# Gates of a three-branch block moved to later attention units, and a norm's weight row spread by matmuls with ones

## The edit

In `STEPS`, the gates and the product of A leave the end of unit 3 for units 5, 6 and 7; the gates of C go from units 6 and 8 to 8 and 9, and the first gate of B from unit 9 to 10. The norm's weight row is loaded to one partition, split, and spread to 128 partitions by matmuls of ones with its two parts, into two PSUM banks. The first tile's normalisation reads it there; VectorE then copies it to SBUF for the others. Only the first tile's statistics now stand ahead of the list; two slot loads go ahead of the second tile of x, and that tile's transposes stand inside the first value projection, ahead of its last slot.

```diff
-    s = [("ht", 0), ("ht", 1), ("stat", 2), ("v", A, 0), ("stat", 3), ...
+    s = [("start",), ("ht", 0), ("stat", 1), ("ht", 1), ("stat", 2), ("v", A, 0), ("stat", 3), ...
...
-    within = {6: gate(C, 0), 8: gate(C, 1), 9: gate(B, 0)}
+    within = {5: gate(A, 0), 6: gate(A, 1), 7: branch_products(A), 8: gate(C, 0), 9: gate(C, 1), 10: gate(B, 0)}
...
-            s += [("v", C, 2), ("sub_scale",), ("v", C, 3)] + first + [("v", C, 4), ("v", C, 5)]
-            s += [("ot", A)] + second + [("v", C, 6), ("v", C, 7)] + branch_products(A)
+            s += [("v", C, 2), ("sub_scale",), ("v", C, 3), ("v", C, 4), ("v", C, 5), ("ot", A), ("v", C, 6), ("v", C, 7)]
...
-    STATS_AHEAD = 2
+    STATS_AHEAD = 1
...
             load_x(0)
+            load(0)
+            load(1)
             load_x(1)
-            for n in range(4):
-                load(n)
+            load(2)
+            load(3)
...
+            nc.gpsimd.memset(ones_row[:, :].bitcast(F32), 1.0).then_inc(pool_made, 1)
...
-            act.dma_start(gain_mix[:, :], norm_mix_g.to_broadcast([P, D])).then_inc(gain_loaded, 16)
+            act.dma_start(gain_row[:, :], norm_mix_g).then_inc(gain_loaded, 16)
...
+            act.wait_ge(gain_loaded, 16)
+            nc.scalar.activation(gain_row_hi[:, :], gain_row[:, :], ACT.Copy).then_inc(gain_high, 1)
...
-                dve.wait_ge(gain_loaded, 16)
-                nc.vector.scalar_tensor_tensor(out=x_all[:, t, :], in0=x_all[:, t, :], scalar=rstd[:, col], in1=gain_mix[:, :],
+                if t:
+                    dve.wait_ge(gain_copied, 2)
+                else:
+                    dve.wait_ge(gain_spread, 2)
+                nc.vector.scalar_tensor_tensor(out=x_all[:, t, :], in0=x_all[:, t, :], scalar=rstd[:, col],
+                                               in1=gain_mix[:, :] if t else ps[:, 2 * HALF:4 * HALF],
...
+            dve.wait_ge(gain_high, 1)
+            nc.vector.tensor_tensor(gain_row_lo[:, :], gain_row[:, :], gain_row_hi[:, :].bitcast(F32), ALU.subtract).then_inc(gain_split, 1)
+            take_mean(0)
+            normalise(0)
+            for h in range(2):
+                nc.vector.tensor_copy(gain_mix[:, h * HALF:(h + 1) * HALF], bank(2 + h)).then_inc(gain_copied, 1)
...
+            for h in range(2):
+                cols = slice(h * HALF, (h + 1) * HALF)
+                nc.tensor.matmul(bank(2 + h), ones_row[:, :], gain_row_hi[:, cols], start=True, stop=False)
+                nc.tensor.matmul(bank(2 + h), ones_row[:, :], gain_row_lo[:, cols], start=False, stop=True).then_inc(gain_spread, 1)
...
-                    for j in range(2):
-                        turn(step + (j,), [x_all[:, t, (4 * j + k) * P:(4 * j + k + 1) * P] for k in range(4)])
+                    if step[1] != 1:
+                        turn_x(step[1])
...
+                        if step == ("v", A, 0) and j == 3:
+                            turn_x(1)
```

More of the change, by code:

```diff
@@ L88, in make_steps @@
 def make_steps():
-    s = [("ht", 0), ("ht", 1), ("stat", 2), ("v", A, 0), ("stat", 3), ("v", A, 1), ("ht", 2), ("ht", 3), ("stat", 4), ("v", A, 2)]
+    s = [("start",), ("ht", 0), ("stat", 1), ("ht", 1), ("stat", 2), ("v", A, 0), ("stat", 3), ("v", A, 1), ("ht", 2), ("ht", 3), ("stat", 4), ("v", A, 2)]
     s += [("cuts", 0), ("ht", 4), ("stat", 5), ("cuts", 1), ("v", A, 3)]
@@ L127, in make_steps @@
         if u == 3:
-            first, second = gate(A, 0), gate(A, 1)
             s += [("q", C, j) for j in range(4)] + [("pv", 3, 0), ("v", C, 0), ("tq", C), ("sub_sq",), ("v", C, 1), ("sub_root",)]
-            s += [("v", C, 2), ("sub_scale",), ("v", C, 3)] + first + [("v", C, 4), ("v", C, 5)]
-            s += [("ot", A)] + second + [("v", C, 6), ("v", C, 7)] + branch_products(A)
+            s += [("v", C, 2), ("sub_scale",), ("v", C, 3), ("v", C, 4), ("v", C, 5), ("ot", A), ("v", C, 6), ("v", C, 7)]
         if u == 7:
@@ L224 @@
 HIGHS_AFTER = (
[L225 to L232, removed]
@@ L233 @@
-    (("th", 5), 6), (("th", 6), 1), (("gu", 7, 3), 5), (("th", 7), 3), (("gu", 8, 3), 3), (("th", 8), 2), (("gu", 9, 3), 4), (("th", 9), 1),
-    (("gu", 10, 3), 1),
+    (("start",), 2), (("ht", 0), 1), (("stat", 1), 1), (("v", A, 5), 1), (("ht", 7), 1), (("v", A, 6), 1), (("v", A, 7), 1), (("forget", 1), 2),
+    (("f_log",), 1), (("ke", 1, 1), 1), (("t", 0, 0), 2), (("pv", 0, 0), 2), (("t", 1, 0), 2), (("t", 2, 0), 1), (("t", 3, 0), 2), (("v", C, 0), 1),
+    (("sub_root",), 2), (("v", C, 2), 1), (("v", C, 7), 1), (("t", 4, 0), 1), (("t", 4, 1), 1), (("gate", 0, 3), 4), (("t", 5, 0), 3),
@@ new lines @@
+    (("gate", 1, 3), 1), (("t", 6, 1), 2), (("pv", 6, 1), 3), (("sc", 7), 2), (("t", 7, 0), 2), (("t", 7, 1), 2), (("q", B, 3), 1), (("v", B, 3), 1),
+    (("tq", B), 3), (("v", B, 7), 2), (("t", 8, 0), 1), (("t", 8, 1), 1), (("pv", 8, 0), 1), (("pv", 8, 1), 2), (("ke", 10, 1), 1), (("t", 9, 1), 1),
+    (("pv", 9, 0), 2), (("t", 10, 0), 1), (("t", 10, 1), 2), (("pv", 10, 0), 1), (("pv", 10, 1), 2), (("gate", 3, 3), 1), (("t", 11, 1), 2),
+    (("ot", B), 6), (("mt", 0), 4), (("mt", 1), 6), (("ht2", 0), 2), (("ht2", 1), 1), (("th", 0), 5), (("th", 1), 3), (("gu", 2, 3), 4),
@@ L235 @@
+    (("th", 2), 3), (("gu", 3, 3), 4), (("th", 3), 3), (("gu", 4, 3), 2), (("th", 4), 4), (("gu", 5, 3), 2), (("gu", 6, 3), 5), (("th", 6), 3),
+    (("gu", 7, 3), 2), (("th", 7), 4), (("gu", 8, 3), 2), (("th", 8), 1), (("gu", 9, 3), 6), (("th", 9), 1), (("gu", 10, 3), 1),
 )
 LOWS_AFTER = (
-    (("ht", 0), 2), (("ht", 1), 2), (("ht", 7), 1), (("v", A, 6), 1), (("forget", 0), 1), (("forget", 1), 3), (("f_abs",), 1), (("t", 0, 0), 1),
-    (("pv", 1, 0), 1), (("t", 2, 0), 2), (("pv", 2, 0), 2), (("ke", 4, 1), 1), (("t", 3, 0), 2), (("pv", 3, 0), 1), (("v", C, 0), 1),
@@ L239 @@
[L239 to L242, removed]
@@ L243 @@
-    (("t", 11, 1), 1), (("ot", B), 4), (("br", B, 0, 1), 1), (("mt", 0), 1), (("out", 0, 0), 2), (("mt", 1), 3), (("out", 0, 3), 1), (("ht2", 0), 2),
[3 rows of a table removed]
+    (("start",), 1), (("ht", 0), 2), (("stat", 1), 1), (("v", A, 7), 1), (("forget", 0), 3), (("forget", 1), 1), (("f_abs",), 2), (("t", 0, 0), 1),
+    (("pv", 1, 0), 1), (("t", 2, 0), 2), (("pv", 2, 0), 2), (("ke", 4, 1), 1), (("t", 3, 0), 2), (("pv", 3, 0), 1), (("sub_scale",), 2),
+    (("v", C, 3), 1), (("ot", A), 1), (("sc", 4), 1), (("pv", 4, 0), 1), (("ke", 6, 0), 1), (("norm", 5), 2), (("t", 5, 1), 2), (("ke", 7, 0), 3),
@@ new lines @@
+    (("norm", 6), 1), (("t", 6, 1), 2), (("norm", 7), 3), (("t", 7, 0), 1), (("t", 7, 1), 3), (("v", B, 4), 5), (("v", B, 6), 2), (("v", B, 7), 1),
+    (("t", 8, 0), 1), (("pv", 8, 0), 1), (("pv", 8, 1), 1), (("norm", 9), 1), (("t", 9, 0), 3), (("pv", 9, 0), 1), (("norm", 10), 2),
+    (("t", 10, 0), 1), (("t", 10, 1), 1), (("norm", 11), 2), (("br", C, 0, 1), 1), (("t", 11, 1), 1), (("pv", 11, 0), 1), (("ot", B), 4),
+    (("br", B, 0, 1), 1), (("mt", 0), 1), (("br", B, 1, 1), 1), (("out", 0, 0), 1), (("mt", 1), 3), (("out", 0, 3), 1), (("ht2", 0), 1),
[3 rows of a table added]
@@ L329, in build @@
     gain_mix, junk = at("gain_mix", [P, D], F32, pt_at), at("square_out", [P, D], F32, pt_at + D * 4)
+    gain_row, gain_row_hi = at("gain_row", [1, D], F32, v_at), at("gain_row_hi", [1, D], F32R, v_at + D * 4)
+    gain_row_lo = at("gain_row_lo", [1, D], F32R, v_at + 2 * D * 4)
     f0, f1 = at("forget_0", [C_HEADS, T], F32, pt_at), at("forget_1", [C_HEADS, T], F32, pt_at + T * 4)
@@ L342, in build @@
     ident_r, causal_r = at("ident_r", [P, P], F32R, place(P * 4)), at("causal_r", [P, P], F32R, place(P * 4))
-    causal = at("causal", [P, P], F32, tmp_at)
+    causal, ones_row = at("causal", [P, P], F32, tmp_at), at("ones_row", [1, P], F32R, tmp_at + P * 4)
     o_low = at("o_low", [P, 2, P], F32, place(2 * P * 4))
@@ L402, in build @@
     b_cuts = [(0, 512), (512, B_VEC + 1)]
-    STATS_AHEAD = 2
+    STATS_AHEAD = 1
     SMALLS = 7
-    POOL_CONSTS = 2
+    POOL_CONSTS = 3
     with ExitStack() as ctx:
@@ L415, in build @@
         x_loaded = [sem(f"x_loaded{t}") for t in range(TT)]
+        gain_high, gain_split, gain_spread, gain_copied = (sem(n) for n in ("gain_high", "gain_split", "gain_spread", "gain_copied"))
         ident_loaded, gain_loaded, tables_loaded, small_loaded, end_loaded = (
@@ L721, in _ @@
                         act.wait_ge(small_loaded, 16 * SMALLS)
-                        act.wait_ge(pool_made, 2)
+                        act.wait_ge(pool_made, 3)
                         nc.scalar.activation(wf_both[:, :, 0:C_HEADS], wf[:, :, :], ACT.Copy).then_inc(wf_high, 1)
@@ L943, in reciprocal_sum @@
                 nc.vector.reciprocal(rinv[:, col], rowsum[:, col]).then_inc(rinv_ready, 1)
-            for t in range(STATS_AHEAD):
-                take_mean(t)
-                normalise(t)
+            dve.wait_ge(gain_high, 1)
[4 more added lines that the diff above has]
+                nc.vector.tensor_copy(gain_mix[:, h * HALF:(h + 1) * HALF], bank(2 + h)).then_inc(gain_copied, 1)
```

(16 more changed lines are left out.)

## The computation

```python
h = _rmsnorm(x, norm_mix_g[l])
proj = h @ w_in[l]
a_q, a_k, a_v, b_q, b_k, b_v, c_q, c_k, c_v, c_f, gates = jnp.split(proj, splits, axis=-1)
...
g = jax.nn.sigmoid(gates.astype(jnp.float32)).astype(x.dtype).reshape(b_, s_, N_BRANCH, D_MODEL)
merged = (g[:, :, 0] * (o_a @ w_br_a[l])
          + g[:, :, 1] * (o_b @ w_br_b[l])
          + g[:, :, 2] * (o_c @ w_br_c[l]))
x = x + merged @ w_out[l]
h = _rmsnorm(x, norm_ffn_g[l])
gt, up = jnp.split(h @ w_gate_up[l], 2, axis=-1)
x = x + (jax.nn.silu(gt) * up) @ w_down[l]
return _rmsnorm(x, final_norm_g)
```

## Baseline

| what | number |
|---|---|
| time, median of 3 | 545.79 us (545.17 to 546.23) |
| the profiled execution, time and span | 544.11 us, 542.3 us |
| spans of the eight cores | 535.1 to 542.3 us |
| TensorE busy | 494.8 us (91%) |
| VectorE busy | 379.5 us (70%) |
| ScalarE busy | 294.2 us (54%) |
| low part of a slot on VectorE (L916) | 146 times, 1240 ns |
| high part of a slot on ScalarE (L635) | 146 times, 1054 ns |
| load of a slot, issue to landing | 146 times, 6.7 us |
| load of a tile of x, issue to landing | 8 times, 10.6 us |
| load of the norm's weight row to all partitions | 512.0 KB, 8.8 us |

### Profiler output for the unedited kernel

One profiled execution on the slowest core, in us unless ns is written; L12 is line 12 of the kernel. 1 busy time (PEld: TensorE's weight loads), 2 busy tenths in 40 slices (PEclk: granted clock), 3 DMA queues, 4 the chain that ended last, 5 costly groups with the idle time before them and its releaser, 6 DMA issues.

```text
span 542.3 us, 6569 instructions; the slowest of 8 cores (535.1 to 542.3 us)
## 1 busy us (share of the span) xinstructions
PE 494.8 (91%) x2385; PEld 404.5 (75%) x2385; DVE 379.5 (70%) x587; ACT 294.2 (54%) x453; POOL 26.0 (5%) x22
## 2 busy tenths in 40 slices
PE   0999999989999999989998999999776999999994
PEld 0777868767787888868787888899765766887883
DVE  1866535976577634327878875487889989988895
ACT  3646337355644713424655733365748778676873
POOL 0000001011100000000000020002500000000000
PEclk9999999999999999989999999999989999999998
DMA  8990037122117032393236370297349999999991
GB/s 211 251 309 9 1 105 244 39 81 77 49 60 243 0 91 81 140 302 124 76 118 228 130 237 1 111 283 220 114 130 337 306 315 312 315 333 343 318 316 40
DMA packets 27831, 94.90 MB, mean 175 GB/s; under 512 B 4380, under 2 KB 4764, under 8 KB 27288
## 3 DMA queue, kind: packets, MB, share of 16 engines
q1 hardware_dynamic: 25232, 84.90, 48.0%
q10 hardware_dynamic: 2568, 9.58, 5.9%
HBM read 93.87 MB, written 0.60 MB: 174 GB/s over the span
## 4 chain that ended last, share of the span: by engine, by line
PE 74%; DVE 14%; ACT 4%; DMA 4%; issue 3%; ACTq 0%; DVEq 0%
PE ps L1192 21%; PE ps L1194 21%; PE ps L1193 20%; PE ps L1237 4%; DVE w_lo L916 3%; DMA w_raw<-in_weights 2%; PE ps L1366 2%; DVE probs L1049 2%; DMA x_all<-in_x 2%; DVE k_stack L1031 1%; DVE k_stack L1030 1%; ACT probs L783 1%; PE ps L1336 1%; PE ps L1337 1%; DVE probs L1064 1%
## 5 line engine op out<-in xcount | busy, mean ns | idle before, releaser
L916 DVE TENSOR_TENSOR w_lo<-w_raw,w_hi 128x1024 fp32r<-128x1024 f32 x146 | 175.7, 1240 | 25.7 <-ACT w_hi L635 24.0
L635 ACT ACTIVATE w_hi<-w_raw 128x1024 fp32r<-128x1024 f32 x146 | 149.2, 1054 | 31.3 <-DMA w_raw<-in_weights 31.0
L1192 PE MATMUL ps<-w_hi,h_hi 128*128 128x512 f32 x328 | 131.9, 402 | 0.6 <-DVE k_stack L1031 0.4
L1193 PE MATMUL ps<-w_lo,h_hi 128*128 128x512 f32 x328 | 129.3, 394 | 0.0
L1194 PE MATMUL ps<-w_hi,h_lo 128*128 128x512 f32 x328 | 129.3, 394 | 0.0
L1192 PE MATMUL ps<-h_hi,w_hi 128*128 128x512 f32 (+2 forms) x192 | 72.2, 376 | 5.0 <-DVE k_stack L1031 2.8
L1192 PEld LDWEIGHTS ps<-w_hi,h_hi 128*128 128x128 f32 x328 | 62.4, 190 | 14.6 <-issue 1.5
L1194 PEld LDWEIGHTS ps<-w_hi,h_lo 128*128 128x128 f32 x328 | 62.4, 190 | 13.5
L1193 PEld LDWEIGHTS ps<-w_lo,h_hi 128*128 128x128 f32 x328 | 62.7, 191 | 12.0
L1193 PE MATMUL ps<-h_lo,w_hi 128*128 128x512 f32 (+2 forms) x192 | 70.5, 367 | 0.0
L1194 PE MATMUL ps<-h_hi,w_lo 128*128 128x512 f32 (+2 forms) x192 | 70.3, 366 | 0.0
(11 more groups left out here) (191 smaller groups left out, 633.2 us busy)
## 6 DMA issues: line engine op xcount, KB each, us to landing
w_raw<-in_weights SPq DMA_DIRECT2D x146, 512.0 KB, 6.7
x_all<-in_x SPq DMA_DIRECT2D x8, 512.0 KB, 10.6
bias<-neg_c_scratch ACTq DMA_DIRECT2D x4, 1024.0 KB, 5.1
bias<-vec_b_scratch ACTq DMA_DIRECT2D x4, 640.0 KB, 6.2
bias<-vec_a_scratch ACTq DMA_DIRECT2D x4, 512.0 KB, 3.9
gain_mix<-in_norm_mix_g ACTq DMA_DIRECT2D x1, 512.0 KB, 8.8
key_mask<-in_mask SPq DMA_DIRECT2D x1, 512.0 KB
key_mask_band<-in_mask SPq DMA_DIRECT2D x1, 512.0 KB, 4.4
```

Of the source, the lines that this page charges most:

```text
L635: nc.scalar.activation(w_hi[r][:, :], w_raw[r][:, :], ACT.Copy).then_inc(w_high[r], 1)
L916: nc.vector.tensor_tensor(w_lo[r][:, :], w_raw[r][:, :], w_hi[r][:, :].bitcast(F32), ALU.subtract).then_inc(w_low[r], 1)
L1192: nc.tensor.matmul(out, s_hi, m_hi, start=first, stop=False)
L1193: nc.tensor.matmul(out, s_hi, m_lo, start=False, stop=False)
```

## Measured

Faster: a run takes 1.2% less time than it did.

The changed kernel takes 538.56 us (median of 4 runs, 537.57 to 539.8), beside 545.48 us for the kernel before on the same chip: a ratio of 0.9879, 95% interval 0.985 to 0.9907. Run a second time, on another chip, the ratio was 0.9898, interval 0.9868 to 0.9927.

A forecast was written before the change was run, and what follows sets the result against it. TensorE, busy 91% of the span, was taken as the bound. From 545.8 us, 4 us for the start and 4 us for the gates came off, rounded up to 538.5 us; 8 in 10 between 533.0 and 543.5 us.

The forecast's parts named there:

- the start: Ahead of the first projection: loading 4 KB of weight row and moving the second tile take about 4 us off.
- the gates and splits: Gate work in units 5, 7 and 10 fills waits, splits same in number: 4 us off.
- x lands about 3 us earlier without the broadcast: At the start: loading 4 KB in place of the 512 KB broadcast lets x land about 3 us earlier.
- The row's own chain ends near 8 us: At the start: row load, high part, low part and four matmuls end near 8 us, against normalisation's 11.85 us.
- Net, about 4 us off the path: The start's sum, with the second tile's eight transposes back inside the first projection and two copies added: about 4 us.
- A's twelve slots close together cost the wait of 2.2 us for w_lo at the end of unit 3: First branch's gates and product pull twelve weight slots close together, causing this wait; all 2.2 us counted as gain.
- About half of the wait of 3.5 us for the turned probabilities: Between 390 and 420 us, gate work fills TensorE's wait; about half of its 3.5 us counted as gain.
- Gate work fills waits in units 5 and 7 too: Gate work in units 5, 7 and 10 fills TensorE's waits; no separate size for units 5 and 7.
- The 3.0 us for o_lo: TensorE's wait for o_lo was expected to stay at 3.0 us.
- The feed-forward part gives some back: Its transfers keep the DMA engines full, so the sum was rounded up to 538.5 us.
- The way to the other side: Units 5 to 10: twelve slots' splits crowd VectorE, units lose 6 us, giving 548 us; slower had chance 0.08.

The follow-up runs named there:

- the new start alone: The change's new start, with gates, first branch's product and split tables from unit 0 on as in the kernel before; ratio to before 0.9983, interval 0.9965 to 1.0002.

## Afterwards

### Why the prediction was right in its total and wrong in its split

The time was forecast at 538.5 us and measured at 538.56; the terms were off on both sides and cancelled.

**The main cause, as the runs show it.** The change is some 1.1% faster because two of TensorE's waits have gone, the larger in unit 10 and the other at the end of unit 3. VectorE works through a fixed order. Where something stands in that order ahead of the low part that TensorE needs next, TensorE waits, unless it has other work there. In the kernel before, this cost most in unit 10, which holds no gate: TensorE waited 6.3 us in it (mean of the cores), of which 3.5 us in one wait, for a low part that stood behind two splits of weight slots. With the new start alone the kernel stood at 0.9983 of the time before (interval 0.9965 to 1.0002), and with those two splits also put one step later, no gate moved, at 0.9921. The change puts a gate into unit 10 and new split tables around it. Against the new start with the old gates and splits it takes 7.2 us less from the scores of unit 10 to those of unit 11, apart from the work that changed place.

At the end of unit 3 it takes 3.8 us less. There the split of the next slot stood in VectorE's order behind the sum that takes in A's product, and the sum waits for TensorE itself; in the change that product is elsewhere. The kernel before, slowest core:

```profile
234.43 0.69 DVE L1129 SCALAR_TENSOR_TENSOR merged<-merged,ps 128x512 f32<-128x512 f32 x1 [2.09 <-PE ps L1194]
235.27 1.22 DVE L916 TENSOR_TENSOR w_lo<-w_raw,w_hi 128x1024 fp32r<-128x1024 f32 x1 [0.15 <-ACT w_hi L635]
236.55 0.50 PE L1192 MATMUL ps<-h_hi,w_hi 128*128 128x512 f32 x1 [2.22 <-DVE w_lo L916]
```

On the seven other cores the split follows that sum at once, without a wait for the high part.

The change pays 4.6 us in units 4 to 7 and 1.6 us ahead of the merge. In all it stands at 0.9879 and 0.9898: the start gives about 0.9 us, the gates and splits together 4.7 to 5.7 us. How that divides between gates and splits is not shown, as they changed together; the two splits alone gave 3.4 us, and their interval (0.9899 to 0.9943) meets the change's. The old places of the gates with a split table tuned throughout were not tried.

A missing gate does not stall a unit by itself: with the new start alone, units 4, 5 and 7 hold none, and TensorE waits 0.2, 0.7 and 1.4 us in them. Moving one gate from unit 9 to 10 gave nothing (0.999), because unit 9 then waited 5.1 us (3.78 for the probabilities and 1.34 for the heads). Three gates in units 8 to 10 with A's left in unit 3 gave 0.9964: the end of unit 3 kept its 3.7 us, and a stall behind three splits in unit 7 used up what units 4 to 7 saved. With those three splits earlier the stall came up in unit 6, and the time was the same (0.9963).

The Trainium skill, page "PSUM — Partial Sum Buffer", section "Engine vs sequencer instructions", calls the queues of ScalarE, VectorE and GpSimdE "strict FIFO". The traces agree: in unit 10 of the kernel before, the low part of the turned probabilities was begun at 395.55 us, behind 4.21 us of splits, and with the two splits moved it was begun before them.

Step by step:

- *x lands about 3 us earlier without the broadcast.* Right: ScalarE's first square starts 3.0 us earlier in the mean of the cores (7.83 to 4.85 us), and with the broadcast put back it starts at 7.7 us.
- *The row's own chain ends near 8 us.* Right: the first normalisation starts between 7.67 and 8.48 us on the eight cores.
- *"Net, about 4 us off the path."* This step failed. The first projection starts 4.0 us earlier (with the broadcast put back only 1.5 us), but the relative-bias products, the first work behind the first three value projections, only 1.74 us. Between the two the stretch grew by 2.24 us: the second tile's eight transposes (0.8 us) now stand inside it, its 72 matmuls take 1.2 us more, as more of them come 0.43 us apart in place of 0.23, and 0.24 us go to longer waits. The transposes were named as coming back, and not subtracted; the slow matmuls were not foreseen. In the measured time the start alone gave 0.9 us, interval -0.1 to 1.9.
- *A's twelve slots close together cost the wait of 2.2 us for w_lo at the end of unit 3.* Right in the place, mis-sized, and the reason was another: the stretch gained 3.8 us, since about 1.4 us of matmuls at half the rate behind that wait went with it, and the split stood behind the product's sum in VectorE's order. The slots landed late as well (ScalarE waited 3.6 us for a load there on the slowest core), so their closeness may be the next limit; no run tried it.
- *About half of the wait of 3.5 us for the turned probabilities.* Right that work in unit 10 pays, and mis-sized: unit 10 gained 7.2 us, as its waits fell from 6.5 to 1.4 us and about 1.5 us of slow matmuls went with them. The new order of the splits acts there beside the gate.
- *Gate work fills waits in units 5 and 7 too.* It did not pay there: against the new start alone, and apart from the moved work, units 4 to 6 take 0.8 us more and unit 7 3.8 us more. Not seen was that the product of A needs a second bank in the middle of unit 7; TensorE waits 3.5 us for it.
- *"The 3.0 us for o_lo" (the low part of the last branch's heads, ahead of the merge) "stays."* It grew to 4.1 us.
- *The feed-forward part gives some back.* No trace shows it: from the merged row to the last matmul two traces of the change have 111.3 and 112.0 us, the kernel before 111.9 and the new start alone 112.9.
- *The way to the other side: the splits crowd VectorE in units 5 to 10, and the units lose 6 us.* Units 4 to 7 lost 4.6 us, but not to splits: in the longest wait there, in unit 7, VectorE reads the scores and makes the keys' low part, with no split between them. Units 8 to 11 gained more (5.4 us). Splits crowding VectorE did stall units that were left without a gate, in other runs.

The start was put 3.1 us too high, and the gates and splits, less the 0.7 us rounded up for the feed-forward part, 1.4 to 2.4 us too low. That the total came within 0.1 us of the forecast is luck.

### What to carry to other kernels

A step with no independent work for the busy engine can cost what its helper engines do in it, and their order decides how much; so look, for each such step, at what stands ahead of the operand that is waited for, and move that before moving work. When work is moved, ask what the place it leaves will show: here a wait moved from unit 10 to 9 and from 7 to 6. A gain at the start is to be read at a step some way behind it, after the parts that were taken out have come back.

### What the runs showed of the hardware

- A broadcast load on one queue delayed another queue's load: 512 KB to 128 partitions from a row of 4 KB made the first tile of x usable 2.9 us later (7.7 against 4.85 us), as the changed kernel with the broadcast put back shows.
- VectorE's split beside GpSimd's mask addition took twice as long. With one gate moved from unit 9 to 10, one split took 2.48 us, against 1.22 us a few steps later (timeline, the same core):

```profile
364.58 3.13 POOL L616 TENSOR_TENSOR bias<-bias,key_mask_band 128x640 f32<-128x640 f32 x2 [50.49 <-DMA bias<-vec_b_scratch]
...
366.31 2.48 DVE L929 TENSOR_TENSOR w_lo<-w_raw,w_hi 128x1024 fp32r<-128x1024 f32 x1
...
372.91 1.22 DVE L929 TENSOR_TENSOR w_lo<-w_raw,w_hi 128x1024 fp32r<-128x1024 f32 x1
```

The Trainium skill, page "SBUF — State Buffer", section "SBUF: two separate sides", has it that a VectorE operation with both inputs in SBUF and a GpSimd operation that reads SBUF take a shared port pair in turns, each for a whole instruction. The longer split agrees; who held the port no row shows.

- A wait can cost more than its length. Behind the idle 3.49 us in unit 7, on the changed kernel's slowest core, twelve matmuls took 5.25 us (293.72 to 298.97), where 12 at 0.228 us would take 2.74; on core 2 of the same run, behind the same idle 3.49 us, they came 0.23 us apart. From 290 to 300 us the granted clock on the slowest core is 0.66:

```profile
290.00:300.00 10.00, 6.51 (x21) 5.16 (x20) 9.29 (x16) 5.24 (x8) 2.08 (x1) 0.66 0.61 169
```
